# Gate and up products of a mixture-of-experts layer: weights stationary in 128x128 blocks, the 96 token rows moving

**Trace summary.** The page is one execution under the profiler, slowest core; times in us unless marked ns, Lnnn a source line. Parts: engine busy times, 40 slices in busy tenths (PEclk is TensorE's granted clock), DMA queues, the critical chain, the costliest instruction groups (busy, mean ns, idle before and its releaser), DMA issues.

```text
span 1854.4 us, 26607 instructions
## 1 busy us (share of the span) xinstructions
PE 1792.7 (97%) x9192; PEld 1378.1 (74%) x9192; DVE 1575.7 (85%) x1492; ACT 1157.9 (62%) x894; POOL 180.6 (10%) x168
## 2 busy tenths in 40 slices
PE   7999999999899989999999999999999999999996
PEld 6899999898667866777777777777777777777773
DVE  5898889898866368999998998999999999899894
ACT  5434555445453146777777777777777777777773
POOL 2000000000000010121121121111111112112000
PEclk9999999999999979999999999999999999999997
DMA  4322222222044249999999999999999999999963
GB/s 125 88 70 78 68 79 79 68 79 69 24 125 159 113 168 353 391 394 402 400 392 385 370 382 369 377 372 376 380 364 372 384 375 366 383 367 375 383 250 109
DMA packets 170386, 485.07 MB, mean 262 GB/s; under 512 B 12215, under 2 KB 94135, under 8 KB 137518
## 3 DMA queue, kind: packets, MB, share of 16 engines
q1 hardware_dynamic: 162606, 461.52, 65.8%
q0 software_dynamic: 7744, 23.08, 5.6%
HBM read 469.88 MB, written 18.87 MB: 264 GB/s over the span
## 4 chain that ended last, share of the span: by engine, by line
PE 89%; DVE 6%; DMA 2%; ACT 1%; issue 1%; SPq 0%; POOLq 0%; DVEq 0%; ACTq 0%
PE ps L877 19%; PE ps L878 19%; PE ps L879 19%; PE ps L590 17%; PE ps L726 4%; PE ps L551 3%; PE ps L618 2%; PE ps L892 2%; DVE conv_out_fm L1488 1%; DVE conv_odd_taps L1488 1%; DVE mixer_weights_lo L1386 1%; PE ps L783 1%; PE ps L785 1%; PE ps L784 1%; DVE weights_lo L1780 1%
## 5 line engine op out<-in xcount | busy, mean ns | idle before, releaser
L1780 DVE TENSOR_TENSOR weights_lo<-raw_weights,weights_hi 128x2048 fp32r<-128x2048 f32 x384 | 870.5, 2287 | 96.1 <-ACT weights_hi L1208 95.7
L1208 ACT ACTIVATE weights_hi<-raw_weights 128x2048 fp32r<-128x2048 f32 x384 | 733.0, 1917 | 248.8 <-PE ps L879 243.7
L877 PE MATMUL ps<-weights_hi,expert_rows_t_hi 128*96 128x512 f32 x1024 | 404.6, 395 | 4.6 <-DVE gate_act L1807 4.6
L878 PE MATMUL ps<-weights_lo,expert_rows_t_hi 128*96 128x512 f32 x1024 | 402.5, 393 | 0.0
L879 PE MATMUL ps<-weights_hi,expert_rows_t_lo 128*96 128x512 f32 x1024 | 402.1, 393 | 0.0
L877 PEld LDWEIGHTS ps<-weights_hi,expert_rows_t_hi 128*96 128x96 f32 x1024 | 166.0, 162 | 73.2 <-issue 5.2
L879 PEld LDWEIGHTS ps<-weights_hi,expert_rows_t_lo 128*96 128x96 f32 x1024 | 165.8, 162 | 71.0 <-issue 0.3
L878 PEld LDWEIGHTS ps<-weights_lo,expert_rows_t_hi 128*96 128x96 f32 x1024 | 166.1, 162 | 68.5
L590 PE MATMUL ps<-u_hi,mixer_weights_hi 128*128 128x264 f32 (+1 forms) x752 | 206.8, 329 | 2.5 <-DVE q_fm L1419 1.8
L877 PE MATMUL ps<-weights_hi,hidden_t_hi 128*96 128x512 f32 x512 | 202.3, 395 | 2.3 <-DVE hidden_t_lo L1786 2.3
L590 PE MATMUL ps<-u_lo,mixer_weights_hi 128*128 128x264 f32 (+1 forms) x752 | 201.9, 322 | 0.0
(11 more groups left out here) (282 smaller groups left out, 2107.6 us busy)
## 6 DMA issues: line engine op xcount, KB each, us to landing
raw_weights<-in_w_gate_up_dram SPq DMA_DIRECT2D x256, 1024.0 KB, 7.7
raw_weights<-in_w_down_dram SPq DMA_DIRECT2D x128, 1024.0 KB, 7.7
mixer_weights<-in_w_in_dram SPq DMA_DIRECT2D x64, 512.0 KB, 4.1
mixer_weights<-in_w_rnn_out_dram SPq DMA_DIRECT2D x8, 512.0 KB, 4.3
w_o_half<-in_w_o_dram SPq DMA_DIRECT2D x2, 2048.0 KB, 10.6
mixer_weights<-in_w_conv_out_dram SPq DMA_DIRECT2D x8, 512.0 KB, 3.7
x_sb<-in_x_dram SPq DMA_DIRECT2D x4, 512.0 KB, 5.4
h_tm<-in_x_dram SPq DMA_DIRECT2D x1, 2048.0 KB, 14.7
```

Of the source, the lines that this page charges most:

```text
L877: mm(out, lhsT=hi[:, k, 0:SLOTS], rhs=w_hi[:, s % SPL, w], start=start, stop=False)
L878: mm(out, lhsT=hi[:, k, 0:SLOTS], rhs=w_lo[s % RAW][:, w], start=False, stop=False)
L1208: A(w_hi[:, s % SPL, :], raw[s % RAW][:], ACT.Copy).then_inc(sem("hi_done"), 1)
L1780: TT(w_lo[s % RAW][:], raw[s % RAW][:], w_hi[:, s % SPL, :].bitcast(F32), ALU.subtract).then_inc(sem("lo_done"), 1)
```

**Starting point.**

| | before |
|---|---|
| time, median of 3 | 1855.04 us |
| time of the profiled execution | 1856.17 us |
| its span | 1854.4 us |
| TensorE matmul busy | 1792.7 us (97%) |
| TensorE weight load busy | 1378.1 us (74%) |
| VectorE busy | 1575.7 us (85%) |
| ScalarE busy | 1157.9 us (62%) |
| mean granted clock of TensorE | 0.98 |
| matmul instructions | 9192 |
| matmuls of gate and up, without bias | 3 x 1024, 1209.2 us busy |
| matmuls of down | 3 x 512, 603.3 us busy |

**Task.**

```python
def expert_block(args):
    xblk, e = args
    gu = xblk @ w_gu[e] + b_gu[e]              # (rows, 1024) @ (1024, 2048)
    gate, up = gu[:, :D_FF], gu[:, D_FF:]
    gate = jnp.minimum(gate, SWIGLU_LIMIT)
    up = jnp.clip(up, -SWIGLU_LIMIT, SWIGLU_LIMIT)
    hdn = (up + 1.0) * (gate * jax.nn.sigmoid(SWIGLU_ALPHA * gate))
    return hdn @ w_dn[e] + b_dn[e]             # (rows, 1024) @ (1024, 1024)
```

**Change tried.** A 128x128 block of the weights becomes the stationary operand, and the 96 turned token rows move. A unit has 16 blocks of columns with three matmuls each: the low part of the weights with the high part of the rows, then the high part of the weights with both parts of the rows. The product comes out turned, with the hidden width on the partitions and four blocks in each of four PSUM banks. A matmul with zero weights and 512 moving columns opens each bank, and all that follow add to it. The bias is added by 16 matmuls of 96 columns in place of four of 512. The turning of the hidden rows is gone, and sigmoid, clamps and products on ScalarE and VectorE work on 128x768 in place of 96x1024. Down is as before.

```diff
-        xt_hi = at("expert_rows_t_hi", [KD, P], F32R, W0)
-        xt_lo = at("expert_rows_t_lo", [KD, P], F32R, W0 + 4096)
+        xt = at("expert_rows_t_hi_lo", [KD, 2, SLOTS], F32R, W0)
+        zero_w = at("zero_columns", [P], F32R, W0 + 6144)
...
-            def gate_up(n, unit0, s0, hidden_before=None):
+            def gate_up(n, unit0, s0):
+
+                def column(j):
+                    return ps[:, j // 4, (j % 4) * P:(j % 4) * P + SLOTS]
+
                 pe.wait_ge(sem("xlo_ready"), n + 1)
                 for u in range(GU_U):
                     pe.wait_ge(sem("lo_done"), unit0 + u + 1)
                     if u == GU_U - 1:
                         pe.wait_ge(sem("selg_ready"), n + 1)
-                    for j in range(4):
-                        if u == 0 and j % 2 == 0:
+                    for j in range(2 * KD):
+                        if u == 0 and j % KD == 0:
                             pe.wait_ge(sem("gate_out" if j == 0 else "up_out"), n)
-                        last = three(ps[0:SLOTS, j, :], u, s0 + u, j * 512, xt_hi, xt_lo, False, start=u == 0)
+                        if u == 0 and j % 4 == 0:
+                            mm(ps[:, j // 4, :], lhsT=zero_w[:], rhs=w_hi[:, s0 % SPL, 0:512], start=True, stop=False)
+                        w = slice(j * P, (j + 1) * P)
+                        mm(column(j), lhsT=w_lo[(s0 + u) % RAW][:, w], rhs=xt[:, u, 0, :], start=False, stop=False)
+                        for c in range(2):
+                            last = mm(column(j), lhsT=w_hi[:, (s0 + u) % SPL, w], rhs=xt[:, u, c, :], start=False, stop=False)
                         if u == GU_U - 1:
-                            last = mm(ps[0:SLOTS, j, :], lhsT=sel_g[:, 0:SLOTS], rhs=b_hl[:, j * 512:(j + 1) * 512],
-                                      start=False, stop=True)
+                            last = mm(column(j), lhsT=b_hl[:, w], rhs=sel_g[:, 0:SLOTS], start=False, stop=j % 4 == 3)
                     last.then_inc(sem("unit_used"), 1)
-                    if u == 1 and hidden_before is not None:
-                        turn_h(hidden_before)
...
-            def turn_h(n):
-                pe.wait_ge(sem("h_act_ready"), n + 1)
-                pe.wait_ge(sem("xlo_ready"), n + 2)
-                for k in range(KD):
-                    last = tr(ps[:, 6 + k // 4, (k % 4) * P:(k % 4) * P + SLOTS], u_act[0:SLOTS, k * P:(k + 1) * P])
-                last.then_inc(sem("h_turned"), 1)
...
             def ht_hi_out(n):
-                act.wait_ge(sem("h_turned"), n + 1)
-                A(ht_hi[:, :, 0:SLOTS], turned_slots(), ACT.Copy).then_inc(sem("hhi_ready"), 1)
+                act.wait_ge(sem("h_act_ready"), n + 1)
+                A(ht_hi[:, :, 0:SLOTS], u_act[:], ACT.Copy).then_inc(sem("hhi_ready"), 1)
```

More of the change, by code:

```diff
@@ L224, in hybrid_block @@
         xe = at("expert_rows", [D], F32, B0 + 61440)
-        xt_hi = at("expert_rows_t_hi", [KD, P], F32R, W0)
-        xt_lo = at("expert_rows_t_lo", [KD, P], F32R, W0 + 4096)
+        xt = at("expert_rows_t_hi_lo", [KD, 2, SLOTS], F32R, W0)
+        zero_w = at("zero_columns", [P], F32R, W0 + 6144)
         ht_hi = at("hidden_t_hi", [KD, P], F32R, W0 + 8192)
         ht_lo = at("hidden_t_lo", [KD, P], F32R, W0 + 12288)
-        g_act = at("gate_act", [FF], F32, W0 + 16384)
-        g_sig = at("gate_sigmoid", [FF], F32, W0 + 20480)
-        u_act = at("up_act", [FF], F32, W0 + 24576)
+        g_act = at("gate_act", [KD, SLOTS], F32, W0 + 16384)
+        g_sig = at("gate_sigmoid", [KD, SLOTS], F32, W0 + 20480)
+        u_act = at("up_act", [KD, SLOTS], F32, W0 + 24576)
         y_sb = at("expert_out", [D], F32, W0 + 28672)
@@ L279, in lvl, with slot_cols @@
             return t.rearrange("p (b two m) -> p b two m", two=2, m=m)
+        def slot_cols(b):
+            return ps[:, b:b + 2, :].rearrange("p a (b c) -> p (a b) c", b=4)[:, :, 0:SLOTS]
         def turned_slots():
@@ L524, in moves @@
                     if isinstance(r, int) and e == 0:
+                        g.memset(zero_w[:].bitcast(F32), 0.0).then_inc(sem("bias_padded"), 1)
+                        pool.wait_ge(sem("bias_padded"), 1)
                         g.engine_nop().then_inc(sem("first_gather_sent"), 1)
                         g.memset(b_hl[2 * E:P, :].bitcast(F32), 0.0).then_inc(sem("bias_padded"), 1)
-                        pool.wait_ge(sem("bias_padded"), 1)
+                        pool.wait_ge(sem("bias_padded"), 2)
                         g.memset(b_hl[2 * E:P, D:2 * D].bitcast(F32), 1.0 / (P - 2 * E)).then_inc(sem("bias_padded"), 1)
-                        pool.wait_ge(sem("bias_padded"), 2)
+                        pool.wait_ge(sem("bias_padded"), 3)
                 pool.wait_ge(sem("h_stored"), 16 * NT)
@@ L930, in experts @@
                 last.then_inc(sem("slot_gates_done"), 1)
-                pe.wait_ge(sem("bias_padded"), 2)
+                pe.wait_ge(sem("bias_padded"), 3)
                 gate_up(base, unit, 0)
@@ L935, in experts @@
                 with pe.Fori(1, E - 1) as e:
-                    gate_up(base + e, unit - DN_U + e * STEP_U, GU_U, base + e - 1)
-                    pe.wait_ge(sem("hlo_ready"), base + e)
+                    gate_up(base + e, unit - DN_U + e * STEP_U, GU_U)
                     turn_x(base + e + 1)
@@ L940, in experts @@
                 e = E - 1
-                gate_up(base + e, unit - DN_U + e * STEP_U, GU_U, base + e - 1)
+                gate_up(base + e, unit - DN_U + e * STEP_U, GU_U)
                 down(base + e - 1, unit - DN_U + e * STEP_U + GU_U, GU_U + GU_U)
-                turn_h_last(base + e)
                 down(base + e, unit - DN_U + E * STEP_U, GU_U)
[L946 to L950, removed]
             experts(0)
@@ L1234, in xt_hi_out @@
                 act.wait_ge(sem("x_turned"), n + 1)
-                A(xt_hi[:, :, 0:SLOTS], turned_slots(), ACT.Copy).then_inc(sem("xhi_ready"), 1)
+                A(xt[:, :, 0, :], turned_slots(), ACT.Copy).then_inc(sem("xhi_ready"), 1)
             def ht_hi_out(n):
-                act.wait_ge(sem("h_turned"), n + 1)
-                A(ht_hi[:, :, 0:SLOTS], turned_slots(), ACT.Copy).then_inc(sem("hhi_ready"), 1)
+                act.wait_ge(sem("h_act_ready"), n + 1)
+                A(ht_hi[:, :, 0:SLOTS], u_act[:], ACT.Copy).then_inc(sem("hhi_ready"), 1)
             def gate_sigmoid(n, unit_end):
@@ L1244, in gate_sigmoid @@
                 act.wait_ge(sem("gate_out"), n)
-                A(g_sig[0:SLOTS, :].rearrange("p (a c) -> p a c", a=2), ps[0:SLOTS, 0:2, :], ACT.Sigmoid,
-                  scale=ALPHA).then_inc(sem("gate_sigmoid"), 1)
+                A(g_sig[:], slot_cols(0), ACT.Sigmoid, scale=ALPHA).then_inc(sem("gate_sigmoid"), 1)
             def y_out(n, e, unit_end):
@@ L1781, in split_lo @@
                    ALU.subtract).then_inc(sem("lo_done"), 1)
[L1783 to L1787, removed]
             def xt_lo_out(n):
-                low_of(xt_lo, xt_hi, "xhi_ready", "x_turned", "xlo_ready", n)
+                dve.wait_ge(sem("x_turned"), n + 1)
+                dve.wait_ge(sem("xhi_ready"), n + 1)
+                TT(xt[:, :, 1, :], turned_slots(), xt[:, :, 0, :].bitcast(F32), ALU.subtract).then_inc(sem("xlo_ready"), 1)
             def ht_lo_out(n):
-                low_of(ht_lo, ht_hi, "hhi_ready", "h_turned", "hlo_ready", n)
+                dve.wait_ge(sem("h_act_ready"), n + 1)
+                dve.wait_ge(sem("hhi_ready"), n + 1)
+                TT(ht_lo[:, :, 0:SLOTS], u_act[:], ht_hi[:, :, 0:SLOTS].bitcast(F32),
+                   ALU.subtract).then_inc(sem("hlo_ready"), 1)
             def gate_and_up(n, unit_end):
                 dve.wait_ge(sem("unit_used"), unit_end)
[L1798 to L1802, removed]
+                TS(u_act[:], slot_cols(2), LIMIT + 1.0, 1.0 - LIMIT, ALU.min, ALU.max).then_inc(sem("up_out"), 1)
             def hidden(n):
                 dve.wait_ge(sem("gate_sigmoid"), n + 1)
-                STT(halves(g_act), ps[0:SLOTS, 0:2, :], LIMIT, halves(g_sig), ALU.min, ALU.mult).then_inc(sem("gate_out"), 1)
+                STT(g_act[:], slot_cols(0), LIMIT, g_sig[:], ALU.min, ALU.mult).then_inc(sem("gate_out"), 1)
                 dve.wait_ge(sem("up_out"), n + 1)
                 dve.wait_ge(sem("gate_out"), n + 1)
-                STT(u_act[0:SLOTS, :], g_act[0:SLOTS, :], ACT_CAP, u_act[0:SLOTS, :], ALU.min, ALU.mult).then_inc(sem("h_act_ready"), 1)
+                STT(u_act[:], g_act[:], ACT_CAP, u_act[:], ALU.min, ALU.mult).then_inc(sem("h_act_ready"), 1)
             def experts_dve(r):
@@ L1864, in experts_dve @@
                     split_lo(unit + first + u, first + u)
-                dve.wait_ge(sem("h_turned"), base + E)
                 ht_lo_out(base + E - 1)
```

**Outcome.** The edit cost 98.1% of the run time.

The changed kernel takes 3674.91 us (median of four, 3670.13 to 3682.91) against 1855.19 us before on the same chip. The ratio is 1.981, with a 95% interval from 1.979 to 1.983: 1820 us slower. The time lies inside the predicted range, but far from where the likeliest case put it (2575 us).

A forecast was written before the change was run, and what follows sets the result against it. The prediction took TensorE to bound the kernel: gate/up weight loads at 0.113 us make 46.1 us per expert against 23.6 us, 22.5 us more, 720 us for 32, giving 2575 us. Range 2500 to 3880 us.

The forecast's parts named there:

- the likeliest case: Gate/up of the 32 experts: each takes 46.1 us against 23.6 us before, 720 us more in all, giving 2575 us.
- TensorE bounds the expert stage, and the lighter drains of the other engines are worth nothing.: Expert stage: TensorE is busy all the time, VectorE and ScalarE wait for it, so shorter drains gain nothing.
- The load of 128 columns sets the spacing of short matmuls, 0.113 us.: Gate/up: unhidden weight loads cost 0.11 to 0.12 us each, taken as 0.113 us; 96 moving columns hide under them.
- 22.5 us more for each expert from the loads.: Gate/up of each expert: 46.1 us after against 23.6 us before with the turns, 720 us for 32 experts.
- The clock stays up in the likeliest case, so 2575 us.: Thin gate/up matmuls: 2575 us assumes full clock; a fall to half the clock was called the large risk.
- 62 us more per expert, near 3850 us, if the clock falls.: Gate/up at half clock: 46 us become about 89, less some 5 us before the fall; down loses about 2 us.
- Several times slower streaming of short moving operands, 3250 us.: Gate/up: short moving operands stream several times slower than 512-column ones, 0.165 us per matmul, about 3250 us in all.
- The strongest way to not slower: Gate/up: loads overlap, only columns count, 0.045 us a matmul, about 20 us per expert, 1740 us; faster given 0.04.

**Why the prediction missed: two mechanisms rightly named, but the fall of the clock taken for the less likely.**

The main cause of the measured outcome is two prices that multiply. For each unit (128 rows by 2048 columns of weights) gate and up went from 12 loads of 96 stationary columns, hidden behind 512 moving columns, to 48 loads of 128 columns that 96 moving columns cannot hide: such a load and its matmul take 0.112 us at full clock. And with 96 columns moving beside those loads TensorE's granted clock fell to 0.50 in each expert, where they take 0.213 us. The kernel went from 1855.19 to 3674.91 us. With 128 columns moving in place of 96, which changes no load, the clock, once up, held at 1.00 through the experts and the kernel took 2636.73 us. The runs show which streams kept the clock, not by what rule the chip decides.

- **TensorE bounds the expert stage, and the lighter drains of the other engines are worth nothing.** Right. TensorE is busy 98% of the span after, and VectorE's busy share fell from 85% to 43%.
- **The load of 128 columns sets the spacing of short matmuls, 0.113 us.** Right in size: 0.112 us in the stretches at full clock. With 64 stationary columns, which leaves out half of gate and up, it was 0.06 us and the kernel took 1908.46 us; with 256 moving columns it was 0.12 us. The Trainium skill, page "TensorE: Matmul & The Clock Gate", section "LDWEIGHTS (loading the stationary operand)", gives the time of a load as its columns divided by 1.2, in ns, which makes an estimate of 107 ns for 128 columns. At full clock the trace agrees, with 112 ns between starts; at half the clock they were 213 ns apart.
- **22.5 us more for each expert from the loads.** Right. With the clock at 1.00 an expert took 57.3 us against 35.4 us, 21.9 us more, which is 701 us over 32 experts.
- **The clock stays up in the likeliest case, so 2575 us.** This is the step that failed. The profile before held a warning: in the router the clock had fallen near 665.6 us (the prediction read 665.8), some 5.5 us into matmuls with few moving columns, and 5 us of 32-column matmuls had not lifted it. It was no proof, as TensorE had also stood still for 0.78 us in that stretch. The prediction took this for a risk, although it had itself worked out that 96 columns (0.04 us) would sit beside each load of 0.11 us, and it gave no row in which so thin a stream kept the clock. In the run, gate and up had 8.3 to 11.7 us at 1.00 and the rest at 0.50, in each expert from the third stretch on. That is the 91.8 - 57.3 = 34.5 us that the clock costs in an expert, 1104 us in 32. Loads and clock together make 1805 us of the 1820 us; the rest lies outside the steady state, and was not taken apart further.
- **62 us more per expert, near 3850 us, if the clock falls.** The right mechanism, somewhat too dear: 56.4 us were measured. The prediction let the clock fall after some 5 us of gate and up, and it took 10.0 us on average, which is most of the difference; it charged down 2 us, and down lost 1.8 us.
- **Several times slower streaming of short moving operands, 3250 us.** It did not happen: 96, 128 and 256 columns ran 0.112, 0.112 and 0.120 us apart at full clock.
- **The strongest way to not slower, loads that overlap each other so that only columns count, 1740 us.** It did not happen: halving the loaded columns halved the spacing, with the moving columns as they were.

The trace of the kernel before also holds a long stretch with 128-column loads that the prediction did not use. In the mixer 264 columns move beside each load (start us, duration, instruction; then the window of the stretch, PEclk third from the end):

```profile
317.17 0.40 PE L590 MATMUL ps<-u_hi,mixer_weights_hi 128*128 128x264 f32 x2
317.41 0.41 PE L590 MATMUL ps<-u_lo,mixer_weights_hi 128*128 128x264 f32 x2
...
316.00:320.00 4.00, 4.00 (x35) 4.00 (x35) 3.30 (x7) 3.99 (x4) 0.00 (x0) 1.00 0.38 112
```

These matmuls start 0.12 us apart at a clock of 1.00. So 264 columns that pass in 0.12 us already spoke against streaming several times slower, and the nearest long stretch that kept the clock had nearly three times the 96 columns of the change.

The clock fell at 2076.9 us with TensorE busy in all 10.44 us of gate and up before that, and it then stayed at 0.50 to the end of gate and up at 2143.84 us with TensorE busy in all 66.94 us. The Trainium skill, page "TensorE: Matmul & The Clock Gate", section "What's actually happening", gives the slow state as the default and as what follows an idle stretch, the fast one as what follows a busy stretch. By the busy time of the profile, this trace agrees with neither part here.

**What to carry to other kernels.**

When the roles of the operands are swapped, count the stationary columns that have to be loaded, not only the columns that move: here a load of 128 fp32r columns costs as much as moving about 256, so a matmul with fewer moving columns pays for the load. Then look in the profile for a stretch with equally few moving columns and read its granted clock, before taking any duration from a stretch at full clock. If a thin stretch can't be avoided, try whether a few useless moving columns that hide behind the load keep the clock up; here 32 of them took 28% off the changed kernel, though it stayed 42% slower than the one before.

**What the runs showed that was not expected.**

- More work ran faster: 128 and 256 moving columns took 2636.73 and 2629.09 us, where 96 took 3674.91 us, with the same loads.
- With 128 moving columns the engine kept a clock it had, but did not win one. At 0.50 it stayed there for all of the first two gate/up stretches, to 860 us, and rose within about 2 us of the first 512-column matmuls of down; at 1.00 it stayed to 2593 us through gate and up matmuls of the same shape. Two other kernels did win it in their first gate/up stretch: with 256 moving columns it rose after some 4 us (at 685.4 us), and with 96 moving columns beside 64-column loads after some 6 us (at 687.9 us).
- In the changed kernel the clock held for 8.3 to 11.7 us of 96-column matmuls before it fell, longer than the prediction had read from the stretch of thin work in the router.
